# Moving expert-weight halves, the last residual store and one ScalarE copy in a one-core decoder-layer kernel

## The chip, the cores and the metric

The kernel runs on one core of one Trainium2 chip. The metric is the device time in microseconds (us). A separate execution was profiled; its trace gives every instruction and transfer with its start from the beginning of the span. PE is TensorE (matmuls), PEld its weight loads, DVE is VectorE, ACT is ScalarE, POOL is GpSimd, SP is SyncE. A name with a q behind it (SPq, POOLq, ACTq) is the issuing side of that engine: its transfers are started there, in program order.

## The reference: what is computed

One decoder layer in f32, 512 prompt tokens and 32 sample tokens (8 sequences of 4), model width 1024. Cut to what matters here:

```python
h   = rms_norm(x, norm1_g) * (1 + scale1) + shift1
q_a, k_a, v_a, q_g, k_g, v_g, og_g, gk_lr, gate_a, gate_b = split(h @ w_in)
o_a = attention(q_a, k_a, v_a)                 # block-sparse, paged cache for the samples
o_g = gla_chunked(q_g, k_g, v_g, log_a, s0)    # 4 heads, gated linear attention
merged = sigmoid(gate_a) * (o_a @ w_branch_a) + sigmoid(gate_b) * (o_g @ w_branch_b)
x   = x + gate1 * (merged @ w_out)             # out projection and residual
h2  = rms_norm(x, norm2_g) * (1 + scale2) + shift2
x   = x + gate2 * hier_moe(h2)                 # 32 experts, each token goes to 2
# one expert: (silu(xb @ w_gate) * (xb @ w_up)) @ w_down; 1024x512, 1024x512, 512x1024
```

## The kernel before

**The stages that matter.** Four GLA heads (loop over `h`), then gates and branches (four rounds each), then the out projection over five token tiles in the order `LATE = [4, 1, 2, 3, 0]` (first the 32 samples, last the first prompt tile), then routing, then the 32 experts. Every expert reads 6.3 MB of weights: gate and up (2 MB each) and down (two halves of 1 MB, f32). They go into three sets of buffers, `p = 0, 1, 2`, and expert e uses set e modulo 3. A buffer is reloaded when PE has finished with it: SP waits for `gate`, `gate_up` or `down` and then issues the load of the expert three further on (`expert_blocks`).

**GLA head, ScalarE.** PE computes the query-key projection in seven partial products (`step_product(QK, h, j)`). ScalarE copies the first one out of PSUM (`first_taken`, L1032), and PE waits for that copy ahead of the third product (`kept`). Between the head's first ACT copy (L1052) and `first_taken` stand a wait for VectorE (`la_min`) and two activations over 544 columns, Abs (L1054) and Exp (L1055).

**Out projection.** For every tile n and half q, PE makes `out_products`, DVE multiplies by the gate row (L1715), adds the residual input (L1718), multiplies by the gain row (L1720); ACT squares (L1168); PE turns the result (`rows_to_features`), ACT copies it into `h2T` (L1176), PE makes the router's logits. ACT scales the rows (L1182) and POOL adds them into a table in DRAM, `h2_dram` (L799, a DMA that accumulates). `h2T` and `out_part` lie in ring buffer 5, in its second half, which is also where the second half of expert 1's down weights will go; `h2g` lies in its first half. The gate and gain rows of the samples and later those of the prompt come into `row_a` and `row_b` (L1159).

**SP's queue around the change.** SP issues, in this order: residual input and gate and up loads (L629, L630, L606), the stores of the new residual of tiles 1 to 3 (`residual_out`, L638), expert 2's up weights, expert 1's gate weights, the store of the last tile, and then it waits for all of `lg_ps`, `h2_out0`, `h2_out1`, `xs_in0`, `xs_in1` before the four down halves of experts 1 and 2 (L611).

**From routing to the first expert.** POOL waits until all rows are in `h2_dram` and DVE has made the index (`idx_ready`, L1855), then it issues two gathers, `xs[0]` and `xs[1]`, 128 rows each (L805). PE turns the rows of `xs[0]` in two halves (`rows_turned`), ACT copies each half (`act_rows`, L1216), and `gate_then_up` of expert 0 waits for both copies (`xsT`). All matmuls are recorded at L1988 or, for turning a tile, L1999.

Of the kernel before, what the change touches and what calls it, by code (L numbers as in the profile page):

```python
# [13 lines left out]
P = 128  # L14
D = 1024
# [95 lines left out]
def layer_kernel(nc, x_prompt, x_sample, c_prompt, c_sample, cache_k, cache_v, state_gla, page_table,  # L111
# [4 lines left out]
    with ExitStack() as ctx:  # L116
# [45 lines left out]
        def grid(v, n):  # L162
            return v.rearrange("p (a b) -> p a b", a=n)
# [340 lines left out]
        h2T = [grid(ring[:, 5, D * (i + 2):D * (i + 3)], KD) for i in range(2)]  # L504
        out_part = grid(ring[:, 5, 3 * D:4 * D], 2)
# [75 lines left out]
        def _(sp):  # L581
# [25 lines left out]

            def down_load(p, which):
                src = w_exp_down[0, which].rearrange("a (h q j) c -> q (a h) (j c)", h=2, j=2)
                for h, landing in enumerate((down_sem(p)[0], second_half[p])):  # L610
                    sp.dma_start(grid(down_at(p), 2)[:, h, :], src[:, h, :]).then_inc(landing, 16)  # L611
# [27 lines left out]

            for n in range(1, PT):  # L640
                residual_out(n)
            sp.wait_ge(*stream[BEFORE_EXPERTS[4]][2])
# [3 lines left out]
            residual_out(PT)  # L646
# [3 lines left out]
            for p in range(2):  # L650
                sp.wait_ge(s(f"xs_in{p}"), 16)
            down_load(1, expert_row(1))
            sp.wait_ge(s("x1_out"), 16 * PT)
            down_load(2, expert_row(2))
# [194 lines left out]
        def _(act):  # L849
# [198 lines left out]
            for h in range(GH):  # L1048
# [3 lines left out]
                act.activation(part, ps[:, 3, GDV:], ACT.Copy).then_inc(s("part_taken"), 1)  # L1052
                act.wait_ge(s("la_min"), h + 1)
                act_chain(act, act.activation(halves(cum), ps[:, 1:3, 0:HALF], ACT.Abs))  # L1054
                act_chain(act, act.activation(cum, cum, ACT.Exp, scale=-1.0))  # L1055
                if h == GH - 1:
                    act.wait_ge(s("late_out"), 64)
                first_taken(QK, h)
# [97 lines left out]
            def late_rows_in(a, b, first, *dims):  # L1156
                for v, kind in ((row_a, a), (row_b, b)):
                    rows = v if first == 0 else v[0:NS, :]
                    act.dma_start(rows, late_source(kind, first, *dims)).then_inc(s("late_in"), 16)  # L1159

            late_rows_in(2, 3, 1, [D, DEC_B], [0, DEC_T])
# [1624 lines left out]
```

## Time and profile before

| what | value |
|---|---|
| time before, median of 3 runs | 1284.29 us (1284.11 to 1284.72) |
| the profiled execution's own time | 1289.69 us |
| its span in the trace | 1288.0 us |
| mean granted TensorE clock | 0.975 |
| busy PE / PEld / DVE / ACT / POOL | 91% / 57% / 42% / 18% / 17% of the span |
| DMA | 368.16 MB, mean 286 GB/s |

The profiled execution's time is 1.69 us more than its span, and 5.40 us more than the median of the runs that were only timed. A busy PE is not PE at its peak, so the 91% alone doesn't say that PE sets the time; the bandwidth by stage and the chain of work that ended last have to be read with it.

### The profile page before, as it was taken

What the parts mean: (1) busy time and instruction counts of PE and PEld (TensorE: products, weight loads), DVE (VectorE), ACT (ScalarE), POOL (GpSimd) and SP (SyncE); (2) the same over time, 40 slices, a digit from 0 to 9 for tenths busy, and PEclk for the clock granted to TensorE, in tenths of its full rate; (3) what the DMA queues carried; (4) which work ended last, traced back from release to release, by engine and by line L of the source; (5) the groups of instructions that cost most, each with busy time, mean ns of one, the idle gap of its engine ahead of it and who ended that gap; (6) DMA issues with size and microseconds to landing.
All of it is one profiled execution on the core that took longest, in us unless ns stands there. A gap on an engine that the chain in (4) does not pass through costs nothing.

```text
span 1288.0 us, 20469 instructions
## 1 busy us (share of the span) xinstructions
PE 1165.9 (91%) x7817; PEld 734.0 (57%) x7817; DVE 542.8 (42%) x1138; ACT 226.8 (18%) x511; POOL 220.4 (17%) x275
## 2 busy tenths in 40 slices
PE   4899998899999999999999998999988788787897
PEld 2344443465667668888887456665544454444464
DVE  3398967463454554454444456222211111111112
ACT  4221225331322321101100222000000000000000
POOL 1432344200110112510000001111111111111001
PEclk9999999999999999999999996999999999989989
DMA  9997999997444443233434637999999999999994
GB/s 369 365 284 271 358 372 386 365 394 294 126 125 146 128 128 93 58 89 89 123 131 179 229 95 248 417 418 413 417 418 419 415 419 416 416 417 419 414 412 159
DMA packets 118409, 368.16 MB, mean 286 GB/s; under 512 B 12620, under 2 KB 58589, under 8 KB 98982
## 3 DMA queue, kind: packets, MB, share of 16 engines
q1 hardware_dynamic: 93424, 304.44, 60.9%
q0 software_dynamic: 21328, 55.24, 13.8%
q10 hardware_dynamic: 3558, 7.13, 1.9%
q8 instruction: 66, 1.08, 0.3%
q14 instruction: 33, 0.27, 0.1%
HBM read 354.61 MB, written 22.36 MB: 293 GB/s over the span
## 4 chain that ended last, share of the span: by engine, by line
PE 67%; DMA 22%; DVE 4%; SPq 3%; ACT 2%; issue 2%; POOL 0%; DVEq 0%; ACTq 0%; POOLq 0%
PE ps L1988 63%; DMA hx<-in_w_exp_up 7%; DMA ring<-in_w_exp_up 7%; DMA hx<-in_w_exp_gate 3%; PE ps L1999 3%; DMA ring<-in_w_in 2%; SPq L611 2%; DMA ring<-in_cache_v 1%; DMA work<-in_x_prompt 1%; DMA h_rows<-ring 1%; DVE work L1943 1%; SPq L606 1%; DVE work L1601 0%; DVE work L1607 0%; ACT hx L867 0%
## 5 line engine op out<-in xcount | busy, mean ns | idle before, releaser
L1988 PE MATMUL ps<-ring,work 128*64 128x256 f32 (+4 forms) x2064 | 302.0, 446 | 39.6 <-DMA ring<-in_w_exp_up 15.0
L1988 PEld LDWEIGHTS ps<-ring,work 128*64 128x64 f32 (+2 forms) x2064 | 160.4, 142 | 161.0 <-issue 89.1
L1988 PE MATMUL ps<-ring,hx 128*32 128x256 f32 (+3 forms) x1104 | 196.9, 449 | 10.6 <-ACT hx L890 4.2
L1988 PE MATMUL ps<-hx,ring 128*128 128x272 f32 x864 | 201.0, 393 | 2.9 <-ACT work L1032 1.9
L1988 PEld LDWEIGHTS ps<-hx,ring 128*128 128x128 f32 x864 | 163.5, 190 | 39.3 <-DVE work L1607 2.7
L1988 PEld LDWEIGHTS ps<-ring,hx 128*32 128x32 f32 (+1 forms) x1104 | 104.9, 143 | 88.5 <-issue 72.4
L1988 PE MATMUL ps<-work 128*32 128x256 f32 (+12 forms) x1186 | 135.4, 400 | 18.4 <-DVE work L1275 8.3
L1988 PE MATMUL ps<-hx,work 128*64 128x256 f32 (+3 forms) x816 | 124.2, 417 | 19.7 <-DMA hx<-in_w_exp_up 8.5
L1941 DVE TENSOR_TENSOR work<-work,ps 128x256 f32<-128x256 f32 x32 | 13.5, 421 | 249.8 <-ACT work L1220 249.8
L1988 PEld LDWEIGHTS ps<-hx,work 128*64 128x64 f32 (+2 forms) x816 | 76.6, 148 | 66.3 <-issue 29.7
L811 POOL DMA_INDIRECT out<-work x32 | 50.5, 1578 | 334.8 <-DVE work L1953 334.8
L1988 PEld LDWEIGHTS ps<-work 128*32 128x32 f32 (+6 forms) x1186 | 60.6, 147 | 74.1 <-issue 55.2
L1220 ACT ACTIVATE work<-ps 128x256 f32<-128x256 f32 x32 | 12.3, 383 | 416.1 <-PE ps L1988 416.1
L1999 PE MATMUL ps<-cst,work 128*128 128x128 f32 (+4 forms) x349 | 56.9, 291 | 14.5 <-DMA hx<-in_shape_table 5.1
L1336 DVE STREAM_TRANSPOSE ring<-ring 128x4096 f32<-128x4096 f32 x15 | 66.3, 4432 | 7.4 <-DMA ring<-in_cache_k 7.3
L1953 DVE SCALAR_TENSOR_TENSOR work<-ps,work 128x512 f32<-128x512 f32 x32 | 24.0, 751 | 107.3 <-PE ps L1988 107.3
L1999 PEld LDWEIGHTS ps<-cst,work 128*128 128x128 f32 (+4 forms) x349 | 45.1, 179 | 37.8 <-issue 21.1
L1502 DVE TENSOR_TENSOR work<-ps,work 128x272 f32<-128x272 f32 x80 | 35.2, 440 | 65.3 <-PE ps L1988 61.5
L1988 PE MATMUL ps<-work,ring 128*128 128x272 f32 (+2 forms) x296 | 62.0, 360 | 0.7 <-ACT ring L1176 0.7
L1988 PEld LDWEIGHTS ps<-work,ring 128*128 128x128 f32 (+1 forms) x296 | 50.3, 190 | 12.1 <-issue 2.7
L1988 PE MATMUL ps<-ring 128*32 128x512 f32 (+1 forms) x248 | 45.5, 499 | 0.0
L577 POOL DMA_DIRECT2D ring<-in_cache_v x64 | 35.3, 552 | 47.3 <-issue 45.5
(340 smaller groups left out, 956.6 us busy)
## 6 DMA issues: line engine op xcount, KB each, us to landing
ring<-in_w_exp_gate SPq DMA_DIRECT2D x21, 2048.0 KB, 40.2
ring<-in_w_exp_down SPq DMA_DIRECT2D x42, 1024.0 KB, 39.1
ring<-in_w_exp_up SPq DMA_DIRECT2D x21, 2048.0 KB, 41.3
ring<-in_w_ada SPq DMA_DIRECT2D x12, 2048.0 KB, 17.3
hx<-in_w_exp_gate SPq DMA_DIRECT2D x11, 2048.0 KB, 40.0
hx<-in_w_exp_up SPq DMA_DIRECT2D x10, 2048.0 KB, 40.7
work<-in_w_exp_down SPq DMA_DIRECT2D x20, 1024.0 KB, 39.9
ring<-in_cache_v SPq DMA_DIRECT2D x64, 256.0 KB, 10.5
```

The source lines that it names most:

```text
L577: eng.dma_start(slot(n)[:, AW * q:AW * q + AW], src).then_inc(sems[SLOT_ORDER[n]], 16)
L606: sp.dma_start(weights_at(p, m), src).then_inc(weights_sem(p, m)[0], 16)
L611: sp.dma_start(grid(down_at(p), 2)[:, h, :], src[:, h, :]).then_inc(landing, 16)
L811: pool.indirect_dma_start(y_rows, bass.IndirectOffsetOnAxis(ap=index, axis=0), ye[r], None, bounds_check=2 * SEQ - 1, oob_is_err=False, co ...
L1220: act.activation(hid[par], ps[:, 2 + par, 0:256], ACT.Silu).then_inc(s("hid_gate"), 1)
L1336: dve.transpose(slot(n), slot(n)).then_inc(s("page_tr"), 1)
L1502: dve.tensor_tensor(dst, ps[:, b.banks[bank], 0:HALF], other, ALU.add).then_inc(b.sem("sums"), 1)
L1941: dve.tensor_tensor(hid[par], hid[par], ps[:, 2 + par, 256:512], ALU.mult).then_inc(s("hid"), 1)
L1943: dve.tensor_copy(hidT[par], ps[:, 6 + par, 0:256]).then_inc(s("hidT"), 1)
L1953: dve.scalar_tensor_tensor(ye[r], ps[:, 4 + par, :], weight, g2h, ALU.mult, ALU.mult).then_inc(s("ye_ready"), 1)
L1988: return pe.matmul(out, lhsT, rhs, start=start, stop=stop, **k)
L1999: return pe.transpose(out, v, ident[0:n, 0:n])
```

## The change

- In each GLA head but the first, ScalarE copies the first query-key product ahead of Abs and Exp instead of behind them. In the last head the wait for `late_out` moves with it.
- `h2T` moves into columns of `mergedT` that the out projection has already read, one buffer per tile, and `out_part` moves into `h2g[1]`. The samples' gate and gain rows get a place of their own (`own_rows`), so the prompt's rows are read into `row_a` and `row_b` at once behind them, with their own semaphore.
- With ring buffer 5's second half free early, the second down half of expert 1 is read when the sample tile has been gained, and that of expert 2 when the residual of tile 3 has been stored. `down_load` is split into `down_half_load`.
- The last residual store goes behind the first gather; SP waits for the first gather only and no longer for the second. The first down half of expert 1 follows the store, that of expert 2 waits until the store has landed.
- Expert 0's gate product starts when the first half of its turned rows is copied, and waits for the second half in its middle.

```diff
@@ SP
             def down_load(p, which):
-                src = w_exp_down[0, which].rearrange("a (h q j) c -> q (a h) (j c)", h=2, j=2)
-                for h, landing in enumerate((down_sem(p)[0], second_half[p])):
-                    sp.dma_start(grid(down_at(p), 2)[:, h, :], src[:, h, :]).then_inc(landing, 16)
+                for h in range(2):
+                    down_half_load(p, h, which)
...
+            sp.wait_ge(s("h2_gained"), 2)
+            down_half_load(1, 1, expert_row(1))
             for n in range(1, PT):
                 residual_out(n)
+            sp.wait_ge(s("row_sq"), 5 * GH + 8)
+            sp.wait_ge(s("h2_gained"), 8)
+            sp.wait_ge(s("x1_out"), 16 * (PT - 1))
+            down_half_load(2, 1, expert_row(2))
             sp.wait_ge(*stream[BEFORE_EXPERTS[4]][2])
             gate_up_load(2, 1, expert_row(2))
             sp.wait_ge(s("out_ps"), 2 * PT + 2)
             gate_up_load(1, 0, expert_row(1))
-            residual_out(PT)
             sp.wait_ge(s("lg_ps"), 5)
             sp.wait_ge(s("h2_out0"), 16 * 3)
             sp.wait_ge(s("h2_out1"), 16 * 2)
-            for p in range(2):
-                sp.wait_ge(s(f"xs_in{p}"), 16)
-            down_load(1, expert_row(1))
+            sp.wait_ge(s("xs_in0"), 16)
+            residual_out(PT)
+            down_half_load(1, 0, expert_row(1))
             sp.wait_ge(s("x1_out"), 16 * PT)
-            down_load(2, expert_row(2))
+            down_half_load(2, 0, expert_row(2))
@@ ACT, GLA heads
                 act.activation(part, ps[:, 3, GDV:], ACT.Copy).then_inc(s("part_taken"), 1)
+                if h == GH - 1:
+                    act.wait_ge(s("late_out"), 64)
+                if h:
+                    first_taken(QK, h)
                 act.wait_ge(s("la_min"), h + 1)
                 act_chain(act, act.activation(halves(cum), ps[:, 1:3, 0:HALF], ACT.Abs))
                 act_chain(act, act.activation(cum, cum, ACT.Exp, scale=-1.0))
-                if h == GH - 1:
-                    act.wait_ge(s("late_out"), 64)
-                first_taken(QK, h)
+                if h == 0:
+                    first_taken(QK, h)
@@ ACT, out projection
-            late_rows_in(2, 3, 1, [D, DEC_B], [0, DEC_T])
+            for v, kind in zip(own_rows, (2, 3)):
+                act.dma_start(v, late_source(kind, 1, [D, DEC_B], [0, DEC_T])).then_inc(s("late_in"), 16)
+            for v, kind in ((row_a, 2), (row_b, 3)):
+                act.dma_start(v, late_source(kind, 0, [0, P])).then_inc(s("small_in"), 16)
...
-                if n >= 2:
-                    act.wait_ge(s("lg_ps"), n - 1)
-                act.activation(h2T[n % 2][:, 4 * q:4 * q + 4, 0:T], grid(ps[:, 4 + q, 0:4 * T], 4), ACT.Copy).then_inc(s("h2T"), 1)
+                act.activation(h2T[n][:, 4 * q:4 * q + 4, :], grid(ps[:, 4 + q, 0:4 * T], 4), ACT.Copy).then_inc(s("h2T"), 1)
...
-                if n == 0:
-                    act.wait_ge(s("h2_gained"), 2)
-                    late_rows_in(2, 3, 0, [0, P])
@@ PE, experts
-                pe.wait_ge(s("xsT"), n)
+                ahead = isinstance(e, int) and e == 0
+                pe.wait_ge(s("xsT"), n - 1 if ahead else n)
...
+                        if ahead and m == 0 and k == KD // 2:
+                            pe.wait_ge(s("xsT"), n)
```

## Rows read from the trace of the kernel before

**Rows 1.** Stages: us, busy by engine, granted clock, DMA share, GB/s

```profile
560.00:640.00 80.00, 80.00 (x351) 66.33 (x350) 39.49 (x79) 9.12 (x22) 5.33 (x4) 1.00 0.45 119
700.00:760.00 60.00, 58.96 (x236) 29.14 (x235) 26.25 (x82) 11.89 (x24) 7.06 (x8) 1.00 0.49 167
780.00:800.00 20.00, 15.74 (x121) 13.50 (x123) 13.04 (x67) 5.33 (x8) 4.05 (x4) 0.50 0.66 197
...
1100.00:1200.00 100.00, 80.68 (x568) 43.48 (x567) 16.55 (x37) 6.08 (x13) 12.57 (x9) 0.95 1.01 417
```

**Rows 2.** The hand-over in short stretches: us, granted clock, DMA share, GB/s

```profile
788.00:790.00 2.00, 0.50 0.09 22
...
792.00:794.00 2.00, 0.50 0.88 197
...
796.00:798.00 2.00, 0.50 0.03 8
798.00:800.00 2.00, 0.50 0.88 274
```

**Rows 3.** The chain of waits: start us, us, what

```profile
781.24 8.19 DMA h_rows<-ring
...
790.31 3.48 DMA work<-h_rows,idx
...
796.87 11.52 PE ps L1988 x106
...
1179.56 44.31 DMA hx<-in_w_exp_up
...
1223.92 4.92 PE ps L1988 x42
```

**Rows 4.** SP's issues, timeline: start us, us, line, tiles

```profile
777.86 0.34 SPq L638 DMA_DIRECT2D out<-work  x1
...
797.07 0.81 SPq L611 DMA_DIRECT2D ring<-in_w_exp_down  x2
...
802.21 0.33 SPq L606 DMA_DIRECT2D ring<-in_w_exp_gate  x1
...
813.24 0.80 SPq L611 DMA_DIRECT2D ring<-in_w_exp_down  x2
```

**Rows 5.** Issue to landing, us; issued 761.4, 777.86, 781.24, 733.0, 805.66, 703.11

```profile
out<-work SPq DMA_DIRECT2D x1, 512.0 KB, 2.6
...
out<-work SPq DMA_DIRECT2D x1, 512.0 KB, 9.0
...
h_rows<-ring POOLq DMA_DIRECT2D x1, 512.0 KB, 8.2
...
h_rows<-ring POOLq DMA_DIRECT2D x1, 512.0 KB, 5.4
...
ring<-in_w_exp_up SPq DMA_DIRECT2D x1, 2048.0 KB, 15.5
...
work<-in_x_prompt SPq DMA_DIRECT2D x1, 2048.0 KB, 8.5
```

**Rows 6.** PE's waits over heads 1 to 3: us, times, longest

```profile
PE ps L1988 <- ACT work L1032: 1.9, 3, 0.6
```

**Rows 7.** Timeline, last GLA head: second product starts on PE, Abs on ACT

```profile
427.86 2.00 PE L1988 MATMUL ps<-hx,work 128*128 128x272 f32 x8
...
428.92 0.62 ACT L1054 ACTIVATE work<-ps 128x544 f32<-128x544 f32 x1 [2.51 <-DVE work L1528]
```

**Rows 8.** Timeline, hand-over: the index on DVE, ACT's two copies for expert 0

```profile
788.34 0.17 DVE L1855 TENSOR_SCALAR idx<-ps 128x16 int32<-128x16 f32 x1
...
795.36 0.60 ACT L1216 ACTIVATE work<-ps 128x512 f32<-128x512 f32 x1 [5.28 <-PE ps L1999]
...
796.22 0.60 ACT L1216 ACTIVATE work<-ps 128x512 f32<-128x512 f32 x1 [0.26 <-PE ps L1999]
```

**Rows 9.** Timeline: the first addition of the residual input

```profile
716.46 0.68 DVE L1718 TENSOR_TENSOR work<-ring,work 32x512 f32<-32x512 f32 x1
```

More of the change, by code:

```diff
@@ L503, in layer_kernel @@
         h2g = [ring[:, 5, D * i:D * i + D] for i in range(2)]
-        h2T = [grid(ring[:, 5, D * (i + 2):D * (i + 3)], KD) for i in range(2)]
-        out_part = grid(ring[:, 5, 3 * D:4 * D], 2)
+        h2T = [mergedT[:, :, TILES[a][0]:TILES[a][0] + TILES[a][1]] for a in LATE]
+        out_part = grid(h2g[1], 2)
+        own_rows = [ring[0:NS, 5, D * i:D * i + D] for i in (2, 3)]
         third = hx[:, :, 0:UNIT]
@@ L606, in gate_up_load, with down_half_load @@
                 sp.dma_start(weights_at(p, m), src).then_inc(weights_sem(p, m)[0], 16)
+            def down_half_load(p, h, which):
+                src = w_exp_down[0, which].rearrange("a (h q j) c -> q (a h) (j c)", h=2, j=2)
+                landing = (down_sem(p)[0], second_half[p])[h]
+                sp.dma_start(grid(down_at(p), 2)[:, h, :], src[:, h, :]).then_inc(landing, 16)
             def down_load(p, which):
-                src = w_exp_down[0, which].rearrange("a (h q j) c -> q (a h) (j c)", h=2, j=2)
-                for h, landing in enumerate((down_sem(p)[0], second_half[p])):
-                    sp.dma_start(grid(down_at(p), 2)[:, h, :], src[:, h, :]).then_inc(landing, 16)
+                for h in range(2):
+                    down_half_load(p, h, which)
             def expert_blocks(e, p, used):
@@ L1154, in _ @@
             act.wait_ge(s("merged"), KD)
[L1156 to L1159, printed above, removed]
-            late_rows_in(2, 3, 1, [D, DEC_B], [0, DEC_T])
+            for v, kind in zip(own_rows, (2, 3)):
+                act.dma_start(v, late_source(kind, 1, [D, DEC_B], [0, DEC_T])).then_inc(s("late_in"), 16)
+            for v, kind in ((row_a, 2), (row_b, 3)):
+                act.dma_start(v, late_source(kind, 0, [0, P])).then_inc(s("small_in"), 16)
             def squared(n, q):
@@ L1709, in tile_half @@
                 v, x1 = h2g[n % 2][0:T, cols], x1_tok[0:T, a, cols]
+                gate_row, gain_row = own_rows if n == 0 else (row_a, row_b)
                 if q == 0:
-                    dve.wait_ge(s("late_in"), 16 * (4 if n == 0 else 6))
+                    if n == 0:
+                        dve.wait_ge(s("late_in"), 16 * 4)
+                    elif n == 1:
+                        dve.wait_ge(s("small_in"), 16 * 6)
                     if n >= 2:
@@ L1714, in tile_half @@
                 dve.wait_ge(s("out_ps"), 2 * n + q + 1)
-                link(dve.tensor_tensor(v, ps[0:T, 2 * (n % 2) + q, :], row_a[0:T, cols], ALU.mult))
+                link(dve.tensor_tensor(v, ps[0:T, 2 * (n % 2) + q, :], gate_row[:, cols], ALU.mult))
                 if n == 0:
@@ L1719, in tile_half @@
                 dve.wait_ge(s("x1"), 2 * n + q + 1)
-                dve.tensor_tensor(v, x1, row_b[0:T, cols], ALU.mult).then_inc(s("h2_gained"), 1)
+                dve.tensor_tensor(v, x1, gain_row[:, cols], ALU.mult).then_inc(s("h2_gained"), 1)
             def tile_variance(n):
@@ L1954, in dve_step @@
                 dve.tensor_scalar(weighted[par], ps[:, 4 + par, :], weight, None, ALU.mult).then_inc(s("weighted"), 1)
-            dve.wait_ge(s("late_in"), 16 * 16)
+            dve.wait_ge(s("late_in"), 16 * 14)
             for e in range(NE):
@@ L2575, in logits_of @@
                 for k in ks:
-                    last = mm(ps[0:T, 6, m * a:m * a + m], h2T[n % 2][:, k, 0:T], wr[:, k, 0:m], k == 0, k == KD - 1, skip_group_check=True)
+                    last = mm(ps[0:T, 6, m * a:m * a + m], h2T[n][:, k, :], wr[:, k, 0:m], k == 0, k == KD - 1, skip_group_check=True)
                 if ks[-1] == KD - 1:
```

## The prediction

> **What bounds the kernel now.** First I read the stages [rows 1]. Up to the out projection PE is the bound: 80.00 of 80 us busy, and 58.96 of 60 in the stretch that holds the out projection, with DMA half idle (shares 0.45 and 0.49). In the experts DMA is the bound: share 1.01 at 417 GB/s while PE works 80.68 of 100 us. One expert's weights are 6.3 MB, so at 417 GB/s an expert costs 15.1 us, and no PE time saved inside that stage moves the end. The reader should see two regimes, and between them a hand-over of 20 us in which neither is full (PE 15.74 of 20, DMA share 0.66). Then the hand-over in short stretches [rows 2]: DMA falls to 0.09 and 0.03, and the full stream begins near 798.5. Then the chain [rows 3]: last row store, gather, PE; later it alternates between PE and weight loads of 44 us, which is time in the queue. The last load that PE waits for lands at 1223.87; from 1223.92 the chain is PE to the end. So the end moves with the time at which the weight stream gets through, and the stream is set by two things: when DMA becomes full, and how many bytes are still to come.
>
> **The QK copy.** In heads 1 to 3 PE waits 1.9 us in all for the copy, 0.63 each [rows 6]. In the last head the first product is complete when PE starts the second, 427.86; the copy (0.4 us) would run from 427.9 to 428.3, and Abs starts at 428.92 because DVE is late, not ACT [rows 7]. So the copy fits into ACT's idle 2.51 us and the whole wait goes: 3 x 0.63 = 1.9 us. The stages behind are PE's, and pass it on. Bound from below 0, if DVE's chain takes over; the value is 1.9, since every product PE makes for DVE also comes earlier. Ln and the scan behind the copy come sooner too.
>
> **Rows and transposes in other buffers.** ACT no longer waits for `lg_ps`; no wait of PE hangs on it, 0. The prompt's gate and gain rows (1 MB) now travel at 706 instead of 720, beside the residual input, issued at 703.11 and landed 8.5 us later, 711.6 [rows 5]. DVE needs it at 716.46 [rows 9]; even if the whole 1 MB (2.5 us at 417 GB/s) went first it lands at 714.1. Cost 0, cover 2.4 us. Without that cover it would be one for one.
>
> **The early halves.** 2 x 1 MB are issued near 720 and 764, where DMA is half idle. Queued behind the first on SP are three stores that nobody needs soon. The second waits for tile 3's store, issued 761.4 and landed 2.6 us later [rows 5], 764.0; behind it waits expert 2's up load, issued at 769.1 before, so 5 us of cover. Cost 0.
>
> **The last store behind the gather.** Before, it is issued at 777.86 [rows 4], ahead of the last row store into `h2_dram`; that one takes 8.2 us against 5.4 for the same store of tile 1 [rows 5]. It lands at 789.45, and the index is ready at 788.51 [rows 8]. The store is the last to end of what DMA has in hand (share 0.09 behind it), so 0.5 MB less (1.3 us) lands it by 788.2; from there the index holds the gather. The gain is capped at 789.45 - 788.51 = 0.9 us. Bounds 0 and 0.9; I take 0.9. The Trainium skill (DMA: Bandwidth & Descriptors, Queues, rings and completion order) says that every DMA engine goes round between queue rows packet by packet. By that rule POOL's row store never stood behind SP's residual store, only beside the 2 MB gate load, and this term would be 0 and the sum 0.9 us less; 8.2 against 5.4 shows that it was slowed, not by which of the two.
>
> **Expert 0 starts on half its rows.** PE starts at 796.87, when the second copy ends; the first ends at 795.96 and PE's own transposes at 796.2 [rows 3, 8]. The first half of the gate product needs only the first copy. Gain 0.65 us at the same clock; 0.3 if the clock rises at the same absolute time; 1.8 at most (below).
>
> **The stream.** PE's chain is now 1.9 + 0.9 + 0.65 = 3.45 us earlier: PE starts at 793.4, and the first gather lands at 791.0 instead of 793.8. I count bytes to the end of expert 3's up load. Before: from 798.5, four halves (4.2 MB), a gather (0.5), gate and up (4.2) = 8.9 MB at 418 GB/s = 21.3 us, 819.8, and the load lands 1.4 us later, 821.2, which is what the trace has: 805.66 + 15.5 [rows 5]. After: SP issues at 791.0 and not at 797.07, since it waits for one gather instead of two; data flows 1.5 us behind, 792.5. In the way are the store (0.5), two halves (2.1), two gathers (1.0) and gate and up (4.2) = 7.9 MB = 18.8 us, to 811.4. PE allows it: gate is released at 802.21 - 3.45 = 798.8, expert 3's down at 813.24 - 3.45 = 809.8 [rows 4], data at 811.3. The queue just doesn't run dry. So the stream gains 819.8 - 811.4 = 8.4 us, of which 3.45 are PE's and 4.95 are this change's bytes. Small transfers are worse than 418: with the gathers and ACT's small loads the stretch from 792 moved 197 GB/s at share 0.88 [rows 2], 224 when full. The store and the first gather (1.05 MB) at that rate cost 4.7 us instead of 2.5, which leaves 2.75. Bounds 2.75 and 4.95; I take 4.3, nearer the upper one since the store and the gather overlap with large packets.
>
> **Sum.** 1.9 + 0.9 + 0.65 + 4.3 = 7.75 us. The profiled execution took 1289.69 (span 1288.0 and 1.69 around it) and would take 1281.9. The median of the timed runs is 5.4 lower, and the terms lie in stages that both have: 1284.29 - 7.75 = 1276.5 us. The ends of the terms give 1.9 + 0 + 0.3 + 2.75 = 4.95 and 1.9 + 0.9 + 1.8 + 4.95 = 9.55, so 1274.7 to 1279.3 for this case.
>
> **Rivals.**
> - *The store's landing holds the queue.* The second set's down half and behind it expert 3's gate wait for the residual store to land. Alone such a store takes 2.6 us, in company 9.0 [rows 5]. With 9.0 it lands at 800.1. What was issued ahead (store, one half, two gathers, 2.6 MB) is through at 792.5 + 6.2 = 798.7, the next half's data come at 801.6, and DMA has been empty for 2.9 us: 1276.5 + 2.9 = 1279.4. For it: the new wait is real, and the gather runs beside the store. Against: the 9.0 came with 4.2 MB ahead of it in SP's queue, now nothing is ahead.
> - *Slower.* The same wait, from the point where it costs more than 7.75 us: the store has to land later than 798.7 + 7.75 - 1.5 = 805, 14 us after its issue. At 16 us the time is 1286. No row has a store of this size above 9.0.
> - *The clock comes back earlier.* Through 780 to 800 PE is granted 0.50 [rows 1, 2], the lower level of 1.2 GHz; it was lost among the gaps behind the out projection and is back at 800.1. The change removes the last gap (0.7 us). If the clock's return goes with the start of unbroken work, that start moves from 796.87 to 791.0 and the return to 794.3, so that 0.9 us instead of 3.2 us of expert 0 run at the lower level. 2.3 us at half rate are 1.2 us: 1275.3 or, with the stream's upper bound, 1274.7. The Trainium skill (TensorE: Matmul & The Clock Gate, Part 1: The HAM clock gate) says that the throttled state is the default and activity releases it, which is the direction of this rival.
> - *The bytes don't matter.* If the halves only fill holes and DMA runs dry at expert 3 anyway, only PE's 3.45 us stay: 1280.8. For it: the margin between 811.4 and 811.3 is nothing. Against: running dry costs only what runs dry.
> - *The copies and loads do nothing*, because DVE or the index chain takes over each time and the stream's start is held elsewhere: 1284.
>
> **Chances and range.** Forecast 0.60; store's landing 0.10; slower 0.05; clock 0.12; bytes don't matter 0.07; nothing 0.06. The likeliest has its own range 1274.7 to 1279.3. PE's tail of 60 us behind the last wait can keep or lose some us by one fall of the clock, so I reach to 1273 below, and above to the two cases at 1279.4 and 1280.8: 1273 to 1281. About 0.2% (2.6 us) is what a measurement of this kernel can tell from no change. Faster by more: 0.60 + 0.10 + 0.12 + 0.07, less 0.02 for those that end just inside: 0.87; within 0.2%: 0.08; slower: 0.05.
>
> **What the changed profile would show.** No wait of PE for ACT L1032 in heads 1 to 3. The last row store lands in under 7.5 us and the gather follows the index. Expert 0's first product starts right behind PE's transposes. SP's store is issued with the first gather's landing, and the second set's half 3 to 4 us later. DMA shows no stretch at 0.03, and expert 3's up load lands near 813 on the old clock of the trace. The last load that PE waits for lands near 1216. The prediction is wrong if the store takes 9 us, if the gathers beside it take twice as long, or if the residual input lands behind 716.

## The result, and the profile after

| | before | changed |
|---|---|---|
| median of the timed runs | 1284.51 us (4 runs, 1284.11 to 1285.97) | 1276.45 us (4 runs, 1275.07 to 1277.95) |
| profiled execution: own time / span | 1289.69 / 1288.0 us | 1277.95 / 1276.2 us |
| mean granted clock of TensorE | 0.975 | 0.983 |

The ratio is 0.9939, 95% interval [0.9927, 0.9951]: 6.3 to 9.4 us faster, 8.06 by the medians. The forecast was 1276.5. A second set of six runs of the same kernel gave 0.9945 [0.9926, 0.9965], with a median of 1278.71; that set is the yardstick of the experiments below. The first median lies 0.05 us from the forecast, and the second 2.2: so close a hit is luck.

The two traces differ by 11.8 us of span, more than the timed runs. 5.27 us of it lie ahead of the first GLA head's first ACT copy (274.55 before, 269.28 after), in code that the change leaves alone; over all traces of this case that point lies between 267.7 and 274.6 us. It is left out, and I compare the rest in segments between landmarks that both traces have.

| from ... to | before, us | after, us | difference |
|---|---|---|---|
| first ACT copy of head 0 ... of head 3 | 151.47 | 149.65 | -1.82 |
| ... SP issues the samples' residual input | 276.72 | 275.81 | -0.91 |
| ... DVE multiplies the last tile's first half by the gate row | 66.47 | 67.38 | +0.91 |
| last tile's second half, the marker ... PE starts expert 0 | 20.45 | 18.55 | -1.90 |
| ... the last weight load that PE waits for lands | 427.00 | 424.21 | -2.79 |
| ... end | 64.13 | 64.11 | 0 |

The sum is -6.5 us; the 7.21 us between the two halves of the last tile are the same in both. The marker, used from here on, is DVE's multiplication of the last tile's second half by the gate row: 776.42 before, 769.33 after. From it to the end of the span took 511.58 us before and 506.87 after.

Stages and the new hand-over by windows (us, busy by engine PE, PEld, DVE, ACT, POOL, granted clock, DMA share, GB/s); they answer to [rows 1, 2]:

```profile
560.00:640.00 80.00, 80.00 (x350) 66.30 (x349) 37.36 (x75) 9.92 (x24) 4.01 (x3) 1.00 0.45 119
700.00:760.00 60.00, 58.06 (x246) 29.02 (x245) 28.80 (x99) 14.74 (x29) 5.84 (x8) 1.00 0.54 184
773.00:793.00 20.00, 16.15 (x135) 13.24 (x137) 13.80 (x70) 5.25 (x8) 4.34 (x4) 0.57 0.77 240
1100.00:1200.00 100.00, 82.54 (x591) 45.32 (x591) 16.46 (x36) 6.00 (x13) 12.58 (x9) 0.95 1.02 417
780.00:782.00 2.00, 2.00 (x26) 2.00 (x26) 0.56 (x4) 1.52 (x3) 0.00 (x0) 0.50 0.07 20
784.00:786.00 2.00, 0.66 (x4) 0.52 (x4) 1.52 (x11) 0.00 (x0) 0.57 (x1) 0.50 0.76 185
786.00:788.00 2.00, 2.00 (x11) 1.67 (x12) 1.83 (x9) 0.61 (x2) 0.00 (x0) 0.50 0.89 300
...
790.00:792.00 2.00, 2.00 (x14) 1.14 (x12) 1.86 (x5) 0.00 (x0) 1.22 (x1) 0.58 1.02 364
...
784.00:809.00 25.00, 23.05 (x183) 15.98 (x184) 14.23 (x55) 2.17 (x4) 3.90 (x3) 0.85 0.95 351
```

The gap with DMA at 0.03 ahead of expert 0 [rows 2] is gone: behind the gather the share is 0.76 and rises. But the last line holds a surprise: over 25 us at a share of 0.95 only 351 GB/s move, not 418. Its first 1.7 us lie ahead of SP's first issue; the 20.5 us from that issue (785.72 to 806.22) moved 360 GB/s at 0.96. The clock comes back at 791.7, 3.8 us behind PE's start of expert 0; before it was 3.2 us.

The chain of waits (start us, us, what); it answers to [rows 3]:

```profile
699.16 13.05 DMA work<-late_mod_rows
712.32 6.47 issue
...
774.15 7.06 DMA h_rows<-ring
...
787.95 11.69 PE ps L1998 x106
...
1167.78 44.31 DMA hx<-in_w_exp_up
1212.13 4.92 PE ps L1998 x42
```

The last row store takes 7.06 us instead of 8.19. New are the first two lines: the prompt's gate and gain rows have come into the chain. The profile names no releaser for the 6.47 us behind them; e9 below shows that they too are a wait for these rows.

SP's issues, timeline (start us, us, line, tiles); they answer to [rows 4]:

```profile
711.91 0.33 SPq L612 DMA_DIRECT2D ring<-in_w_exp_down  x1
...
756.62 0.34 SPq L612 DMA_DIRECT2D work<-in_w_exp_down  x1
...
785.72 0.34 SPq L643 DMA_DIRECT2D out<-work  x1
786.11 0.43 SPq L612 DMA_DIRECT2D ring<-in_w_exp_down  x1
789.99 0.33 SPq L612 DMA_DIRECT2D work<-in_w_exp_down  x1
793.46 0.33 SPq L607 DMA_DIRECT2D ring<-in_w_exp_gate  x1
796.91 0.33 SPq L607 DMA_DIRECT2D ring<-in_w_exp_up  x1
```

From issue to landing, us; the load of expert 3's up weights (issued 796.91), the early half (711.91), the last residual store (785.72), the last row store (774.15); they answer to [rows 5]:

```profile
ring<-in_w_exp_up SPq DMA_DIRECT2D x1, 2048.0 KB, 12.6
...
ring<-in_w_exp_down SPq DMA_DIRECT2D x1, 1024.0 KB, 9.5
...
out<-work SPq DMA_DIRECT2D x1, 512.0 KB, 4.3
...
h_rows<-ring POOLq DMA_DIRECT2D x1, 512.0 KB, 7.1
```

The last GLA head's ACT, timeline; it answers to [rows 7]. The first product's copy now stands ahead of Abs, and Abs starts 2.89 us behind the head's first copy (L1062), as before (428.92 - 426.02 = 2.90), with 0.40 us of idle time left:

```profile
418.93 0.39 ACT L1062 ACTIVATE cmp<-ps 128x256 f32<-128x256 f32 x1 [1.18 <-PE ps L1998]
421.03 0.40 ACT L1042 ACTIVATE work<-ps 128x272 f32<-128x272 f32 x1 [1.71 <-PE ps L1998]
421.82 0.63 ACT L1068 ACTIVATE work<-ps 128x544 f32<-128x544 f32 x1 [0.40 <-DVE work L1534]
```

DVE in the out projection, timeline: the first use of the prompt's gate row in the kernel before and in the changed one, and the changed kernel's index:

```profile
725.87 0.69 DVE L1715 TENSOR_TENSOR ring<-ps,work 128x512 f32<-128x512 f32 x1 [5.55 <-issue]
...
718.79 0.69 DVE L1725 TENSOR_TENSOR ring<-ps,work 128x512 f32<-128x512 f32 x1 [6.48 <-issue]
...
780.43 0.18 DVE L1865 TENSOR_SCALAR idx<-ps 128x16 int32<-128x16 f32 x1
```

This wait is called the stall below. DVE waited for these rows before, too, 5.55 us; new are 0.93 of the 6.48. Before, the rows were issued at 719.91 and used 6.0 us later. Now they are issued from 698.66 on, ahead of the residual input's landing, and used 20 us later. Counted from the samples' residual input, the first use came 23.1 us later before and 24.1 now: the rows set off earlier and came no earlier.

What the rows travelled beside shows in the DMA queues' packets from 703 to 715 (queue, packets, MB, share of 16 engines); q1 carries SP's weights, q10 ACT's rows:

```profile
q1 hardware_dynamic: 280, 3.91, 78.3%
q10 hardware_dynamic: 274, 0.99, 22.3%
```

The two queues move the same number of packets, 280 and 274, but SP's are 14.0 KB each and ACT's 3.6 KB. So the rows get a fifth of the bandwidth, 0.99 MB in 12 us or 82 GB/s, for as long as weights flow. ACT's queue still moves 30 packets from 715 to 717 and the last 5 from 717 to 719, just ahead of DVE's use at 718.79.

### The profile page after: what moved, and what is told of

Its sections match the earlier page's. It is cut to its first block, busy times and chain, and to the rows that moved or that the text cites. A ratio compares the mean times of both kernels' runs of the same rounds, so it can differ in the third digit from the quotient of the medians.

```text
span 1276.2 us, 20459 instructions
## 1 busy us (share of the span) xinstructions
PE 1156.6 (91%) x7817; PEld 727.6 (57%) x7817; DVE 542.8 (43%) x1138; ACT 226.9 (18%) x511; POOL 221.0 (17%) x275
## 4 chain that ended last, share of the span: by engine, by line
PE 65%; DMA 22%; SPq 5%; DVE 3%; issue 2%; ACT 2%; ACTq 0%; POOL 0%; DVEq 0%; POOLq 0%
PE ps L1998 62%; DMA hx<-in_w_exp_up 10%; DMA ring<-in_w_exp_up 7%; PE ps L2009 3%; SPq L612 3%; DMA ring<-in_cache_v 1%; DMA ring<-in_cache_k 1%; SPq L607 1%; DMA work<-late_mod_rows 1%; DMA work<-in_x_prompt 1%; SPq L578 1%; DVE work L1953 1%; DMA h_rows<-ring 1%; SPq L576 0%; DVE ring L1342 0%
## 5 line engine op out<-in xcount | busy, mean ns | idle before, releaser
L1998 PE MATMUL ps<-work 128*32 128x256 f32 (+11 forms) x1266 | 143.3, 390 | 19.8 <-DVE work L1281 8.7
L1998 PE MATMUL ps<-hx,work 128*64 128x256 f32 (+3 forms) x816 | 120.8, 407 | 17.2 <-DMA hx<-in_w_exp_up 7.6
L1998 PEld LDWEIGHTS ps<-work 128*32 128x32 f32 (+5 forms) x1266 | 68.6, 147 | 78.3 <-issue 57.8
L2009 PEld LDWEIGHTS ps<-cst,work 128*128 128x128 f32 (+4 forms) x349 | 45.1, 179 | 38.3 <-issue 22.1
L1998 PE MATMUL ps<-work,ring 128*128 128x272 f32 x216 | 52.8, 392 | 0.0
L1998 PEld LDWEIGHTS ps<-work,ring 128*128 128x128 f32 x216 | 41.0, 190 | 8.5
## 6 DMA issues: line engine op xcount, KB each, us to landing
ring<-in_w_exp_gate SPq DMA_DIRECT2D x21, 2048.0 KB, 39.7
work<-in_w_exp_down SPq DMA_DIRECT2D x20, 1024.0 KB, 39.5
```

The source lines that it names most:

```text
L1998: return pe.matmul(out, lhsT, rhs, start=start, stop=stop, **k)
L2009: return pe.transpose(out, v, ident[0:n, 0:n])
```

## The experiments

Each kernel is the changed one with one edit, timed against the kernel before. The last column is the trace's time from the marker to the end of the span, which leaves out all that happened earlier. Kernels that differ in nothing behind the marker (changed, changed again, e1, e3, e8, e9) give 505.4 to 508.6 there, so less than some 3.2 us in this column is noise. The same kernels have expert 3's up load landed 38.3 to 40.2 us behind the marker and PE's start of expert 0 18.5 to 19.6 us behind it. The difference of two ratios of the table is uncertain by 0.2 to 0.3%, some 3 to 4 us.

| kernel | edit | ratio, 95% interval | median, us | marker to end, us |
|---|---|---|---|---|
| before | | | 1284.51 | 511.6 |
| changed | | 0.9939 [0.9927, 0.9951] | 1276.45 | 506.9 |
| e0 | the changed kernel again | 0.9945 [0.9926, 0.9965] | 1278.71 | 506.8 |
| e1 | QK copy behind Abs and Exp again | 0.9976 [0.9962, 0.9990] | 1282.35 | 508.6 |
| e2 | no early halves | 0.9974 [0.9961, 0.9988] | 1282.07 | 510.0 |
| e3 | first early half behind a store | 0.9941 [0.9924, 0.9958] | 1277.96 | 508.6 |
| e4 | last residual store ahead again | 0.9952 [0.9936, 0.9967] | 1279.54 | 506.6 |
| e5 | last residual store beside the gather | 0.9945 [0.9928, 0.9962] | 1278.74 | 506.4 |
| e6 | expert 0 waits for all its rows | 0.9948 [0.9928, 0.9969] | 1279.01 | 507.2 |
| e7 | SP waits for both gathers | 0.9940 [0.9922, 0.9958] | 1278.32 | 506.6 |
| e8 | prompt's rows issued late again | 0.9969 [0.9954, 0.9984] | 1281.01 | 505.4 |
| e9 | expert 2's gate load later | 0.9932 [0.9906, 0.9959] | 1277.01 | 506.5 |
| e10 | two more quarters early | 0.9950 [0.9932, 0.9967] | 1279.09 | 506.3 |
| e11 | e9 and e10 together | 0.9943 [0.9929, 0.9957] | 1277.44 | 506.3 |

**e0, the changed kernel again.** No edit; it gives the yardstick and the spread between two executions.

> The changed kernel itself, once more, as the yardstick for the three beside it. Theory and rivals alike: 0.9939 of the kernel before, within its interval of 0.9927 to 0.9951 (1275 to 1278 us).

Measured: 0.9945, and nearly the segments of the first trace (marker to expert 0 18.53 us, against 18.55; the stretch from the samples' residual input to the last tile 67.65 us, against 67.38).

**e1, the QK copy put back.** Is the copy worth its 1.9 us, or does DVE's chain take over?

```diff
-                if h == GH - 1:
-                    act.wait_ge(s("late_out"), 64)
-                if h:
-                    first_taken(QK, h)
                 act.wait_ge(s("la_min"), h + 1)
                 ... Abs, Exp
-                if h == 0:
-                    first_taken(QK, h)
+                if h == GH - 1:
+                    act.wait_ge(s("late_out"), 64)
+                first_taken(QK, h)
```

> Undoes the earlier query-key copy alone. The trace of the changed kernel shows each of the heads 1 to 3 shorter by 0.91 us (2.73 in all), not by the 0.63 that PE was shown waiting. Theory: the whole 2.7 us come back, 1279.2 us; the distances from ACT's first copy of one head to that of the next are those of the kernel before again, 53.60 and 45.66 us. Rival: the term was PE's shown wait, 1.9 us, and the other 0.8 came with something else of the change: 1278.4, heads 0.63 longer each.

Measured: 0.9976 against the yardstick's 0.9945, some 4.0 us lost, uncertain by some 3. In the trace, ACT's first copies of heads 2 and 3 (L1062) stand 45.66 us apart, as before, where the changed kernel has 44.76:

```profile
375.63 0.38 ACT L1062 ACTIVATE cmp<-ps 128x256 f32<-128x256 f32 x1 [1.18 <-PE ps L1995]
...
421.29 0.38 ACT L1062 ACTIVATE cmp<-ps 128x256 f32<-128x256 f32 x1 [1.18 <-PE ps L1995]
```

The three heads and the stretch behind head 3 (276.72 us) have their old lengths, 2.7 us in all. That DVE's chain takes over fell. The copy is worth 2.7 us, 0.91 a head, more than PE's 0.63 in the waits [rows 6]. That view of the waits shows the matmuls'; the weight load behind the same release had waited 0.87 us in the kernel before (timeline, PEld):

```profile
430.71 0.30 PEld L1988 LDWEIGHTS ps<-hx,ring 128*128 128x128 f32 x2 [0.87 <-ACT work L1032]
```

**e2, no early halves.** How much are the 2.1 MB worth, and do they cause DVE's stall?

```diff
-            sp.wait_ge(s("h2_gained"), 2)
-            down_half_load(1, 1, expert_row(1))
             for n in range(1, PT):
                 residual_out(n)
-            sp.wait_ge(s("row_sq"), 5 * GH + 8)
-            sp.wait_ge(s("h2_gained"), 8)
-            sp.wait_ge(s("x1_out"), 16 * (PT - 1))
-            down_half_load(2, 1, expert_row(2))
...
-            down_half_load(1, 0, expert_row(1))
+            down_load(1, expert_row(1))
             sp.wait_ge(s("x1_out"), 16 * PT)
-            down_half_load(2, 0, expert_row(2))
+            down_load(2, expert_row(2))
```

> Undoes the early halves alone: both second halves of the down weights are read behind the first gather, as the first halves are. Theory: the stream is bound by its bytes from the first gather on, so 2.1 MB more at 418 GB/s cost 5.0 us, and the stall of 0.9 us that the late gate and gain rows of the prompt make in the out projection goes, if it was the first half that held them up: 1280.6 us. Rival: PE's releases bind the stream and the halves fill holes: 0 to 1 us, 1276.4 to 1277.4. For the stall, the rival is that SP's 6 MB of other loads hold the rows up in any case: then the rows still land 20 us behind their issue and 5.0 us come back whole, 1281.4.

Measured: 0.9974, 3.7 us lost by the ratios, uncertain by some 3, and 3.1 by the trace behind the marker. Expert 3's up load lands 43.0 us behind the marker instead of 38.3 to 40.2, outside the scatter. The issue to landing of that load, and DVE's stall:

```profile
ring<-in_w_exp_up SPq DMA_DIRECT2D x1, 2048.0 KB, 15.3
```

```profile
720.79 0.69 DVE L1719 TENSOR_TENSOR ring<-ps,work 128x512 f32<-128x512 f32 x1 [6.53 <-issue]
```

So the halves are worth some 3 to 4 us. The traces put them below the 5.0 that their bytes take at 418 GB/s (the load lands 2.8 to 4.7 us later); the interval of the ratios doesn't exclude 5.0. The stall is unchanged (6.53 us) with no half on its way: the half doesn't cause it.

**e3, the first early half behind the first residual store.** The same question from the other side: the half goes out later, at its full use.

```diff
             sp.wait_ge(s("h2_gained"), 2)
+            residual_out(1)
             down_half_load(1, 1, expert_row(1))
-            for n in range(1, PT):
+            for n in range(2, PT):
                 residual_out(n)
```

> The changed kernel with the first early half (expert 1) issued behind the residual store of tile 1 instead of ahead of it, some 10 us later. Theory: that half, on SP's queue, is what held up the prompt's gate and gain rows on ACT's queue (they landed 20 us behind their issue); without it they land in time and PE's stall of 0.9 us around 723 goes: 1275.5 us. Rival: SP's 6 MB of residual input, gate and up loads ahead of it hold the rows up, and the stall stays: 1276.4.

Measured: 0.9941, within the noise of the yardstick; the stretch from the samples' residual input to the last tile is 66.98 us instead of 67.38. The stall is nearly all there, as the timeline of DVE shows:

```profile
717.10 0.69 DVE L1725 TENSOR_TENSOR ring<-ps,work 128x512 f32<-128x512 f32 x1 [6.08 <-issue]
```

**e4 and e5, the place of the last residual store.** In e4 it goes out as before, ahead of the last row store; in e5 ahead of SP's wait for the first gather, and so beside the gather.

```diff
 e4
+            residual_out(PT)
             sp.wait_ge(s("lg_ps"), 5)
             sp.wait_ge(s("h2_out0"), 16 * 3)
             sp.wait_ge(s("h2_out1"), 16 * 2)
             sp.wait_ge(s("xs_in0"), 16)
-            residual_out(PT)
 e5
+            residual_out(PT)
             sp.wait_ge(s("xs_in0"), 16)
-            residual_out(PT)
```

> Puts the last residual store back where it was, ahead of the waits for the row table, the rest as changed. Theory: the last row store lands 1.1 us later again (8.2 us instead of 7.1), the gather with it; but the store's 0.5 MB (1.3 us at 418 GB/s, 2.3 at the rate of small transfers) no longer stand in the stream behind the gather, and nothing waits for its landing: between 0 and -1.2 us, 1275.2 to 1276.4. Rival: the store was hidden in the stream and only the gather's delay shows: +1.1 us, 1277.5.

> The last residual store is issued when the row table is complete, one step before SP's wait for the first gather; DMA is at a share of 0.07 in these 2 us. Theory: 0.5 MB leave the stream and the gather is slowed by less: -1.3 us, down to -2 us, 1274.5 to 1275.2. Rival: the store goes through the same engines as the gather's packets and delays the gather by its own 1.3 us, and everything with it: 0 to +0.5 us, 1276.4 to 1277.

Measured: 0.9952 and 0.9945. The time doesn't tell either from the yardstick, yet the traces are as the theory has them up to the gather. In e4 the row store takes long again, and POOL's gather waits 8.56 us for it; PE starts expert 0 at 791.30 (timeline, POOL and PE):

```profile
785.26 1.12 POOL L815 DMA_INDIRECT work<-h_rows,idx  x1 [8.56 <-DMA h_rows<-ring]
...
791.30 1.97 PE L1998 MATMUL ps<-ring,work 128*64 128x256 f32 x8
```

In e5 the gather is issued as in the changed kernel, 12.8 us behind the marker, but takes 5.1 us instead of 3.5 beside the store (issue to landing):

```profile
work<-h_rows,idx POOLq DMA_INDIRECT x1, 5.1
```

PE starts expert 0 20.3 and 20.2 us behind the marker, 1.7 late, and that costs nothing that can be seen: expert 3's up load lands 38.2 and 37.6 us behind the marker, at and below the low end of 38.3 to 40.2. That fits a trade, in which the store's half megabyte is out of the stream's way and the stream gets back what PE loses; the times are too coarse to show its two sides. No gain from the store's new place can be seen.

**e6, expert 0 waits for all its rows.**

```diff
-                ahead = isinstance(e, int) and e == 0
+                ahead = False
```

> Undoes the early start of expert 0 on half its rows. PE's gate product then starts some 0.7 us later and so do the releases of the buffers. Theory: the stream still has about 2 us of work in hand when expert 3's down weights are issued (issued 804.5, the up load before them lands at 809.5), so later releases cost nothing: 0 us, 1276.4. Rival, as the prediction had it: the releases bind, 0.65 us come back, 1277.1.

Measured: 0.9948. PE now waits 0.69 us for ACT's second copy, where it has no wait in the changed kernel (timeline of PE):

```profile
790.68 4.65 PE L1998 MATMUL ps<-ring,work 128*64 128x256 f32 x28 [0.69 <-ACT work L1222]
```

PE starts expert 0 3.03 us behind its first transpose instead of 2.27, so the mechanism is there. But the up load lands at 39.0, and the early start is worth nothing that can be seen.

**e7, SP waits for both gathers.** The prediction had the stream start with the first gather's landing.

```diff
-            sp.wait_ge(s("xs_in0"), 16)
+            for p in range(2):
+                sp.wait_ge(s(f"xs_in{p}"), 16)
             residual_out(PT)
```

> SP waits for both gathers again before the store and the first halves, the rest as changed. Theory: the bytes bind and the stream starts later, when the second gather lands (788.1 instead of 785.7 at the least): +2.4 us less what the second gather is faster alone, 1.5 to 2.4 us: 1278 to 1278.9. Rival: DMA would run dry at expert 3's loads anyway, so the start doesn't matter: 0, 1276.4.

Measured: 0.9940. SP issues the store 19.1 us behind the marker instead of 16.4, and the up load lands at 39.5 all the same. Timeline of SP, and the windows from the start of its issues:

```profile
788.47 0.34 SPq L643 DMA_DIRECT2D out<-work  x1
788.86 0.43 SPq L612 DMA_DIRECT2D ring<-in_w_exp_down  x1
791.44 0.33 SPq L612 DMA_DIRECT2D work<-in_w_exp_down  x1
```

```profile
788.50:809.00 20.50, 19.89 (x185) 14.10 (x183) 10.36 (x34) 0.98 (x2) 3.04 (x2) 1.00 0.96 391
```

Beside the gather the stream is slow: over the 20.5 us from SP's first issue it moves 360 GB/s at a share of 0.96 in the changed kernel, and 391 at 0.96 here, behind both gathers. Starting the stream earlier gave no gain that can be seen. In this trace the clock came back 1.0 us behind PE's start of expert 0 instead of 3.8, and that too was worth nothing that could be seen.

**e8, the prompt's rows issued late again**, behind the sample tile as in the kernel before, with all else as changed.

```diff
-            for v, kind in ((row_a, 2), (row_b, 3)):
-                act.dma_start(v, late_source(kind, 0, [0, P])).then_inc(s("small_in"), 16)
...
                 squared(n, 1)
+                if n == 0:
+                    act.wait_ge(s("h2_gained"), 2)
+                    for v, kind in ((row_a, 2), (row_b, 3)):
+                        act.dma_start(v, late_source(kind, 0, [0, P])).then_inc(s("small_in"), 16)
                 turned_taken(n, 0)
```

> The changed kernel with the prompt's gate and gain rows issued where the kernel before has them, after the samples' tile is gained, some 14 us later. Without the first early half ahead of the residual stores (the run before this one) PE's stall of 0.9 us only halved, and without both halves it was still there; so the early half is not what makes it. Theory: 1 MB on ACT's queue beside 6 MB on SP's is served last, and moving it ahead moved it into that crowd; issued late it meets an empty DMA but for the half, and lands no later: from SP's issue of the residual input to DVE's use of the last tile 66.5 us as before instead of 67.4 to 67.6, 0.9 us faster, 1275.5 in the units of the first measurement. Rival: with the early half beside them the rows are late either way: 67.4, no change.

Measured: 0.9969, 3.1 us lost by the ratios, as much as their uncertainty. DVE waits 9.33 us and PE 4.5 (timeline of DVE, PE's waits from 700 to 775 as us, times, longest):

```profile
723.62 0.69 DVE L1727 TENSOR_TENSOR ring<-ps,work 128x512 f32<-128x512 f32 x1 [9.33 <-issue]
```

```profile
PE ps L2011 <- DVE ring L1732: 4.5, 3, 1.9
```

The stretch to the last tile is 71.94 us instead of 67.38. Late rows now travel beside the early half, which the kernel before didn't have: from 716 to 720 SP's queue moves 110 packets here beside ACT's 117, and in the kernel before 16 beside 288 from 720 to 726. So moving the rows ahead isn't free of cost, but it is what makes the early half affordable: without it some 4.6 us of the gain are lost there.

**e9, expert 2's gate load later.** If SP's bytes hold the rows, 2 MB less beside them should end the stall.

```diff
-            sp.wait_ge(*stream[BEFORE_EXPERTS[3]][2])
-            gate_up_load(2, 0, expert_row(2))
...
             down_half_load(1, 1, expert_row(1))
-            for n in range(1, PT):
+            residual_out(1)
+            sp.wait_ge(*stream[BEFORE_EXPERTS[3]][2])
+            gate_up_load(2, 0, expert_row(2))
+            for n in range(2, PT):
                 residual_out(n)
```

> The changed kernel with expert 2's gate load (2 MB) issued behind the first residual store, so that the prompt's rows travel beside 4 MB instead of 6. Theory (rows are served last among SP's loads): they land some 5 us earlier, the stall goes and the stretch is 66.5 us. The 2 MB find DMA half idle 25 us later and cost nothing: 0.9 us faster. Rival: the rows are slow by themselves, 128 partitions reading one row of DRAM: they land 19 us behind their issue as before, no change.

Measured: DVE uses the gate row at 713.14 with no wait left, and the stretch is 66.28 us (timeline of DVE):

```profile
713.14 0.69 DVE L1726 TENSOR_TENSOR ring<-ps,work 128x512 f32<-128x512 f32 x1
```

In this kernel SP's queue has run dry when the rows end; its packets and ACT's from 708 to 711 (queue, packets, MB, share of 16 engines):

```profile
q1 hardware_dynamic: 49, 0.54, 45.0%
q10 hardware_dynamic: 141, 0.51, 44.0%
```

ACT's rows move 170 GB/s there. The cause of the long wait is shown: SP's loads beside the rows (the early half alone was cleared by e2 and e3). The time, 0.9932 and 1277.01 us, is the lowest ratio of the study, with an interval that holds the yardstick's; by the trace the edit is worth the 1.1 us of the stretch.

**e10, two more quarters early, and e11, both edits together.** The first halves of the down weights were still loaded behind the hand-over. Each is cut in two, and one quarter (0.5 MB) of each goes early, with a semaphore of its own.

```diff
+            def down_quarter_load(p, j, landing, which):
+                src = w_exp_down[0, which].rearrange("a (h q j) c -> q (a h) (j c)", h=2, j=2)
+                piece = slice(D * j, D * j + D)
+                sp.dma_start(grid(down_at(p), 2)[:, 0, piece], src[:, 0, piece]).then_inc(landing, 16)
...
             down_half_load(2, 1, expert_row(2))
+            down_quarter_load(2, 1, s("quarter2"), expert_row(2))
             sp.wait_ge(*stream[BEFORE_EXPERTS[4]][2])
             gate_up_load(2, 1, expert_row(2))
+            sp.wait_ge(s("h2_out1"), 16 * 2)
+            down_quarter_load(1, 1, s("quarter1"), expert_row(1))
...
-            down_half_load(1, 0, expert_row(1))
+            down_quarter_load(1, 0, down_sem(1)[0], expert_row(1))
             sp.wait_ge(s("x1_out"), 16 * PT)
-            down_half_load(2, 0, expert_row(2))
+            down_quarter_load(2, 0, down_sem(2)[0], expert_row(2))
```

> A further 1 MB leaves the hand-over: the second quarter of the down weights of expert 2 is read right behind its early half, that of expert 1 when tile 3's rows are in the row table. Theory: bytes between the first gather and expert 3's loads bind the stream; the two halves took 3.0 us out of it for 2.1 MB (traces without and with them), so 1 MB takes 1.5 us, less 0.6 for the last row store that the second quarter meets: 0.9 us faster, 1275.5. Rival: DMA already runs dry when expert 3's gate buffer is released (issued 24.1 us behind the marker, landed 8 to 11 us later), and PE's releases bind from here: 0, or 0.6 slower by the row store.

> Both edits that showed something in their traces, together: expert 2's gate load behind the first residual store (the stall goes: the stretch to DVE's use of the last tile 66.3 us instead of 67.4, in the one trace) and the two further quarters out of the hand-over (expert 4's up load landed 1.4 us earlier behind the marker, but the time didn't show it). Theory: the two add up, 66.3 us and the stream 1 us earlier, 0.9925 of the kernel before. Rival: the quarters only move DMA's idle time, and the time is that of the first edit alone, 0.9932.

Measured: 0.9950 and 0.9943. Another megabyte out of the stream's way buys nothing that can be seen. Expert 3's up load lands 38.8 and 39.7 us behind the marker, where kernels with the same code behind the marker have 38.3 to 40.2, and the marker to the end is 506.3 in both. e11 doesn't add up to more than e9.

## Why the prediction was right, and where its steps were off

- **The QK copy: the mechanism right, the size 2.7 us instead of 1.9** (traces and e1). The term was read from matmul waits; the idle time of the weight loads, 0.87 us each, was nearer to the 0.91 that a head lost. The bound "0 to 1.9" was too low at its upper end.
- **"Rows and transposes in other buffers: cost 0" failed.** It had the 1 MB of rows landed by 714.1 at the latest, on the clock of the kernel before, 11.4 us behind the samples' residual input. They were issued from 698.66 on and DVE could use them at 718.79, 24.1 us behind it. DVE had waited for them before as well, 5.55 us, which the prediction didn't read. The residual input was in time (9.0 us from issue to landing), so the named cover held; what was missed is that the rows themselves could be late. They go beside 6 MB of SP's: residual input, up and gate weights. With 2 MB less there they were in time (e9). The changed profile has the mechanism in numbers: packet for packet beside the weights, the rows get 82 of 410 GB/s, and 1.05 MB at that rate are 12.8 us, where the prediction had 2.5. The rule of the Trainium skill that the prediction cited for POOL's row store (DMA: Bandwidth & Descriptors, Queues, rings and completion order: an engine goes round between the queue rows packet by packet) says just this, and the trace agrees with it here, 280 packets against 274; I had weighed it at the wrong transfer. The price is 0.91 us in the two traces, 66.47 against 67.38; the other kernels that leave this code alone have 67.2 to 68.3, so it is 0.8 to 1.8. PE waits for DVE's gain product three times, 2.8 us in all, against 1.0 before.
- **"The early halves: cost 0" held.** e2 has the same stall without them. The second one went out at 756.62 and the up load behind it at 762.02, which is the same place relative to the marker as before (7.3 us ahead of it). It held because of the rows' new place (e8).
- **The store behind the gather: 0.9 forecast, 1.12 measured at the gather, and nothing seen at the end.** The row store landed in 7.1 us, under the 7.5 named, but the index was ready at 780.61 and the landing came at 781.21, so the landing and not the index still ended last. On the stated cap of 0.9: DVE's index came 11.3 us behind the marker instead of 12.1, which raised it. That the gather's gain is passed on is what no run bears out: e4 starts PE 1.8 us later with the time unchanged within its interval. The prediction's other case, 0 at the gather, is wrong: the row store took 7.06 us without the residual store, and in e4 with it the gather is issued 1.5 us later. Nor does that 0 follow from the rule that the prediction cited for it, since its premise, that the row store met only the gate load, was wrong. The queues' packets in the two us from 2.8 us behind the row store's issue show it (q0 is POOL's, q1 SP's; kernel before, 784 to 786, then the changed one, 777 to 779):

```profile
q1 hardware_dynamic: 143, 0.49, 60.3%
q0 software_dynamic: 40, 0.16, 41.0%
...
q0 software_dynamic: 89, 0.32, 91.5%
q1 hardware_dynamic: 1, 0.00, 0.0%
```

SP's 143 packets are of 3.4 KB, where the gate load's just before (781.24 to 784: 60 packets, 0.79 MB) were of 13 KB: the residual store was still moving. Why POOL's queue moved nothing at all in those first 2.8 us, where in the changed kernel it moved 33 packets, stays open.
- **Expert 0 on half its rows: 0.65 forecast, 0.78 at PE, nothing seen at the end** (e6).
- **The stream: right in total, wrong in its make-up.** Behind the marker the prediction had 0.9 + 0.65 + 4.3 = 5.85 us; the trace has 4.7. Of this e2 shows 3.1 for the two halves, where 2.1 MB at 418 GB/s were put at 5.0. The other 1.6 us lie between the kernel before and e2, and no single edit of e4, e6 or e7 takes them back; they are within the scatter of 3.2 us, and their place stays open. Two steps found no support: that SP's earlier start matters (e7), and that all bytes travel at 418 GB/s but for 1 MB of small transfers. In the 20.5 us from SP's first issue they moved at 360 (the changed kernel) to 391 (e7). The count fits the kernel before, from 798.5, and e2, where it gives 42.9 behind the marker and the trace 43.0. For the changed kernel it gives 38.1, and the traces with the same code have 38.3 to 40.2. Why it fits e2, whose stream also starts beside a gather, no run shows. The lower bound of 2.75, which took small transfers as slow, was nearer than my 4.3.
- **The sum.** 2.7 - 0.9 + 4.7 = 6.5 us by the traces, against 7.75 forecast and 8.06 timed with 6.3 to 9.4. The size came out right in part by luck, since misses of both signs met: 0.8 too little for the copy, 0.9 for the longer wait left out, and 1.2 too much behind the marker. Of all edits two show a loss clear of the noise when they alone are taken back, the copy (e1, 4.0 us by the ratios) and the early halves (e2, 3.7), and the rows' new place that the early half needs stands at its edge (e8, 3.1); the first two together are as much as the whole gain of 7.1 in the second set. The gather, the half rows and the earlier stream, 1.55 us of the sum and a part of the 4.3, can't be told from nothing.
- **The rivals.** The store's landing holds the queue: it landed 4.3 us behind its issue, not 9.0, and the second half went out at 789.99; it fell. The slower case by the same wait fell with it. The clock's earlier return: it came 3.8 us behind PE's start, as late as before, and where it did come at 1.0 (e7) no gain is seen, though the rival's 1.2 us are less than the runs resolve. For the change itself it fell. The Trainium skill (TensorE: Matmul & The Clock Gate, Part 1: The HAM clock gate) says that activity releases the throttle; the traces don't speak against that, but the earlier start that I had drawn from it brought no earlier return. "The bytes don't matter" fell with e2, 3 to 4 us lost; but the next megabyte (e10) shows no gain any more, so this rival may be right about where the gain ends.

## What to carry to other kernels

Where the stream of weights sets the end, count a moved transfer at what it takes away from the stream, and check whether a half-megabyte that leaves the hand-over isn't paid back at the same place: here 2.1 MB were worth 3 to 4 us, and 1.7 us at PE's start nothing that could be seen. A transfer moved ahead must be asked twice, what it delays and what delays it; compare packet sizes, not bytes: packets of 3.6 KB beside packets of 14 KB got a fifth of the bandwidth. Reading a wait of PE, look at its weight loads too: they showed 0.87 us where the matmuls showed 0.63, and 0.91 was the gain.

## What the runs showed of the hardware that was not expected

- Two queues with work, SP's and ACT's, shared the DMA engines by packets and not by bytes: 280 packets of 14.0 KB against 274 of 3.6 KB in 12 us, and from 705 to 717 in e0 272 against 269, in e2 268 against 271. So the rows' 1 MB, issued from 698.66 on, could not be used before 718.79, although SP's residual input, issued 3.6 us earlier, took only 9.0 us to land. With 2 MB less of SP's beside them they were there by 713.14.
- A DMA share of 0.96 stood for 360 GB/s with gathers and small loads in the mix, for 391 GB/s with fewer, and for 417 GB/s in the experts' steady stream (share 1.02). The share alone doesn't tell how fast bytes move.
- The granted clock's return behind the same work came after 3.2, 3.8 and 1.0 us in three executions (before, changed, e7). The cause of the difference stays open; no run ties it to the change.
- POOL's last row store, which adds into DRAM, moved no packet in the first 2.8 us behind its issue in the kernel before, while SP's queue moved 60. In the changed kernel it moved 33 beside SP's 66 in as long a stretch. The cause stays open.
